# Hybrid decoder layer on 8 cores: sample steps spread over all attention steps, first gathers asked for during the gate, first scan products ahead of the in-chunk matrices

## The chip, the cores and the metric

The kernel runs on all 8 cores of one Trainium2 chip. Every core does the same program on its own data: one prompt of 2048 positions and 4 samples of one position each. The metric is the device time of the slowest core in microseconds. The kernel before took 1498.47 us, the median of three runs.

## The reference, cut to what matters

One decoder layer. A projection gives q, k, v and u. Head group A attends with two softmax maps per head, prompt and samples apart; head group B is a complex diagonal state-space scan of u with a gelu and a gate; both go through one output projection, and a gated convolution FFN follows.

```
s = einsum('bqhcd,bkhcd->bchqk', q, k) * ATT_HEAD_DIM ** -0.5     # 4 heads, c = 2 maps
p = softmax(where(mask, s, NEG_INF));  pd = p[:, 0] - lam * p[:, 1]
o = rmsnorm(einsum('bhqk,bkhe->bqhe', pd, v))
# samples: the same over 8192 cached positions, found by a page table
k_past = cache_k[i][page_table];  v_past = cache_v[i][page_table]
# head group B
h = associative_scan(lambda_bar, B_bar u);  y = gelu(Re(C h) + D u);  z = y * sigmoid(y @ w_glu)
x = x + concat(o, z) @ w_o;   x = x + conv_ffn(rmsnorm(x))
```

## The kernel before, in words

Each core runs four stages, with a barrier of all engines between them (`stage_end`, L68): the entry (norm, projection, rotary; to about 220 us of the span), the scan stage of head group B (220 to 400 us), the attention stage (400 to 880 us) and the output stage with the FFN (880 us to the end). The change touches the second and third.

**Scan stage** (`ssm_stage`). Sixteen chunks of channels go through a loop. PE projects a chunk's inputs into PSUM tile `pb` (`pe_in`, L700); DVE turns and scans them (`dve_scan`, L712 to L722); POOL turns them back into `hb` (`pool_turn`, L730 to L735); PE makes the output `py` from `hb`, the weights `wC` and the in-chunk matrices `KK` (`pe_out`, L748 to L754); DVE adds the skip term (`dve_skip`, L760), ScalarE the gelu. Ahead of the loop stand `pe_matrices`, which transposes `bT` into the weights `wB` (L650) and then multiplies the in-chunk matrices `pkk` (L661, 128 matmuls in 8 groups, each evicted by ScalarE into `KK` at L639), and the samples' products `pbs` (L788). PE comes to the first `pb` only behind them. DVE first builds `wC` (L429 to L433) and tables of angles (L677 to L679, the third of these in the loop, behind the first skip). After the loop the result goes to DRAM and back by SP's queue (`y_scr`, `uTd`, `ys_scr`, `uS`, L768 to L777) to change its layout, and the gate follows: PE L834, ScalarE sigmoid L846, DVE product L854.

**Attention stage** (`attn_stage`). The prompt is 160 steps (head, block of 512 queries, block of 128 keys) in 16 groups of 4, 8, 12 or 16 steps. In a step PE makes the two maps' scores for the next step (`pe_qk`, L1120, on the diagonal also L1126), ScalarE takes their exponential (L1182), and PE multiplies with the values (`pe_av`, L1138). At the end of a group, counted from its last step L, ScalarE copies the sums out (L1171), DVE combines the maps at step L+1 (`dve_combine`, L1228 to L1234), ScalarE squares the result (L1202) and DVE takes the mean at L+3 (L1214), POOL takes the root at L+3 (L1209), DVE scales at L+4 (L1221), and PE transposes it at L+5.

The samples' attention runs in between. The cache of a sample is 16 pieces of keys and 16 of values, 1 MB each in DRAM, gathered by POOL's indirect DMA into four buffers `s_kt` (L111) and four `s_vb` (L1039; cast to bf16). A key piece costs DVE a product (L120) and a reduction (L121), and then its buffer is free; a value piece costs PE four matmuls into `s_pso` (L1098). The first sample's keys are gathered and reduced in the entry stage (`kt_early`), so 48 key pieces and 64 value pieces remain. When a sample's keys are complete, ScalarE takes the exponential (L1083) and DVE normalizes into `s_pdz` (L1069 to L1079) before its first value piece can be used. `ORDER` lists these 112 sample steps: value, key, value, key, and the last sample's 16 value steps alone at the end. `slot_of` puts sample step number k into attention step number k:

```
slot_of = dict(enumerate(ORDER))
```

so steps 0 to 111 each carry one and steps 112 to 159 none. Every engine follows this order, since each engine's program is written step by step. On POOL the gather of piece T waits for the use of piece T-4 in the same buffer (`k_red` for keys, `s_v` for values). POOL's first instructions of the stage are the loads of `wob` (L1627, 8 DMAs for the output stage), then three gathers of values and three of keys, then a memset of `s_pdz` (L1033).

## Time and profile before

| | us |
|---|---|
| median of three runs | 1498.47 |
| runs | 1496.1, 1572.95, 1498.47 |
| profiled execution: time | 1499.31 |
| profiled execution: span of core 2, the slowest | 1497.7 |
| spans of the other cores | 1482.2 to 1493.8 |

Engine busy shares over the span are PE 70%, DVE 59%, ACT 37%, POOL 24%. The chain that ended last is by engine PE 35%, DMA 27%, DVE 17%; its largest single entry is the gathers of keys (`s_kt<-cache_k`, 15%). These shares are averages over stages with different limits, so the stages are read one by one. All times below are from the start of core 2's span. PEclk is the granted TensorE clock, 1.0 being 2.4 GHz and 0.5 being 1.2 GHz.

### The profile page before, as it was taken

To read this page: it belongs to the slowest core of one execution; us is meant where nothing else is said; L and a number is where in the kernel's file an instruction comes from. 1 tells how busy PE (TensorE), PEld (TensorE's weight loads), DVE (VectorE), ACT (ScalarE), POOL (GpSimd) and SP (SyncE) were. 2 spreads that over 40 slices of the span, in tenths; PEclk is the share of its full clock that TensorE was granted. 3 is DMA by queue.
4 is the path that set the end of the run, shared out by engine and by line. 5 is a ranking of instruction groups with operands and counts; after the bars stand their busy time and mean duration, and the time that the engine had idled before them with its cause. 6 is when DMAs were issued, how large, how long until landed. Compare 5 with 4: busy or idle time off the path is not lost.

```text
span 1497.7 us, 18305 instructions; the slowest of 8 cores (1482.2 to 1497.7 us)
## 1 busy us (share of the span) xinstructions
PE 1055.2 (70%) x6114; PEld 522.7 (35%) x6152; DVE 889.3 (59%) x1258; ACT 548.0 (37%) x1115; POOL 357.1 (24%) x344
## 2 busy tenths in 40 slices
PE   1698933333446656566676637679999999999998
PEld 0244422221113222233224413334545454544443
DVE  3488896996458878799612115556666666632222
ACT  2366623321324334344348703223333333321111
POOL 1333232676235545565220000000010000000000
PEclk9899965555757776776689859989999999999999
DMA  7977514022399999999890045522244223013331
GB/s 128 254 224 242 200 39 102 0 57 62 43 216 256 254 239 259 248 251 255 170 153 1 1 99 172 174 95 50 50 74 76 50 50 63 1 59 113 112 113 57
DMA packets 68834, 189.58 MB, mean 127 GB/s; under 512 B 14548, under 2 KB 29396, under 8 KB 60552
## 3 DMA queue, kind: packets, MB, share of 16 engines
q0 software_dynamic: 30656, 124.79, 37.4%
q1 hardware_dynamic: 38088, 63.62, 13.7%
q8 instruction: 52, 0.85, 0.2%
q14 instruction: 38, 0.31, 0.1%
HBM read 216.49 MB, written 29.62 MB: 164 GB/s over the span
## 4 chain that ended last, share of the span: by engine, by line
PE 35%; DMA 27%; DVE 17%; issue 9%; ACT 5%; POOL 4%; SPq 2%; POOLq 1%; DVEq 0%; ACTq 0%
DMA s_kt<-cache_k,s_idx 15%; PE opx L1505 11%; PE opx L1432 9%; PE opx L1427 6%; DMA xscr<-oxt 5%; PE fpa L1427 3%; DMA xt<-xp 3%; DVE s_sc L121 2%; DMA s_vb<-cache_v,s_idx 2%; DVE s_kt L120 2%; ACT eE L1182 1%; DMA winb<-w_in 1%; DMA bufT<-sconv 1%; PE psS L1120 1%; ACT cbuf L1443 1%
## 5 line engine op out<-in xcount | busy, mean ns | idle before, releaser
L1182 ACT ACTIVATE eE<-psS 128x512 bf16<-128x512 f32 (+3 forms) x320 | 153.1, 532 | 129.2 <-PE psS L1126 62.2
L1432 PE MATMUL opx<-hn2T,wup 128*128 128x410 bf16 (+1 forms) x880 | 171.8, 337 | 13.7 <-DVE mT L1472 8.5
L1098 PE MATMUL s_pso<-s_vb,s_pdz 128*16 128x512 bf16 x256 | 92.1, 498 | 105.2 <-DMA s_vb<-cache_v,s_idx 96.7
L1505 PE MATMUL opx<-wdb,mT 128*128 128x512 bf16 (+1 forms) x733 | 162.4, 382 | 3.4 <-DVE mT L1472 2.7
L120 DVE TENSOR_TENSOR s_kt<-s_kt,s_qbc 128x2048 f32<-128x2048 f32 x48 | 109.9, 2289 | 48.4 <-DMA s_kt<-cache_k,s_idx 45.7
L1427 PE MATMUL opx<-hn2T,wup 128*128 128x412 bf16 (+1 forms) x592 | 116.7, 339 | 0.0
L1432 PEld LDWEIGHTS opx<-hn2T,wup 128*128 128x128 bf16 x880 | 79.7, 97 | 98.8 <-issue 44.7
L1138 PE MATMUL psO<-vA,eE 128*128 128x129 bf16 x1088 | 113.3, 258 | 0.4 <-ACT eE L1182 0.2
L1120 PE MATMUL psS<-qkT 64*128 64x512 bf16 (+3 forms) x320 | 70.6, 433 | 60.6 <-ACT eE L1182 42.9
L121 DVE TENSOR_REDUCE s_sc<-s_kt 128x32 f32<-128x2048 f32 x48 | 109.7, 2286 | 1.6
L1039 POOL DMA_INDIRECT s_vb<-cache_v,s_idx x64 | 87.7, 1371 | 86.7 <-PE s_pso L1098 69.2
L1505 PEld LDWEIGHTS opx<-wdb,mT 128*128 128x128 bf16 (+1 forms) x748 | 72.9, 98 | 92.9 <-issue 5.4
L1443 ACT ACTIVATE cbuf<-opx,f_cvb,f_cvw 128x410 f32<-128x410 f32 (+1 forms) x74 | 51.3, 693 | 145.7 <-PE opx L1427 145.7
L1138 PEld LDWEIGHTS psO<-vA,eE 128*128 128x128 bf16 x1088 | 81.6, 115 | 59.5 <-issue 59.3
L1404 POOL DMA_DIRECT2D wup<-w_up x22 | 11.8, 545 | 373.3 <-PE opx L1432 363.4
L1464 DVE SCALAR_TENSOR_TENSOR cbuf<-opx,f_cvw,cbuf 128x410 f32<-128x410 f32 (+1 forms) x74 | 47.6, 643 | 70.3 <-ACT cbuf L1443 70.3
L111 POOL DMA_INDIRECT s_kt<-cache_k,s_idx x48 | 67.9, 1414 | 73.3 <-DVE s_sc L121 43.2
L1361 PE MATMUL opx<-wob,mixT 128*128 128x512 bf16 (+1 forms) x264 | 64.1, 395 | 21.8 <-DVE oxt L1379 13.3
L1520 DVE TENSOR_TENSOR dxt<-dxt,opx 128x1024 f32<-128x1024 f32 (+1 forms) x17 | 20.7, 1220 | 94.4 <-PE opx L1505 94.4
L1098 PEld LDWEIGHTS s_pso<-s_vb,s_pdz 128*16 128x16 bf16 x256 | 21.7, 100 | 149.3 <-issue 141.0
L1427 PEld LDWEIGHTS opx<-hn2T,wup 128*128 128x128 bf16 x592 | 57.5, 97 | 46.8 <-issue 1.3
L1512 ACT ACTIVATE djunk<-dxt 128x1024 bf16<-128x1024 f32 (+1 forms) x17 | 18.0, 1056 | 140.5 <-DVE dxt L1520 140.5
(278 smaller groups left out, 1763.4 us busy)
## 6 DMA issues: line engine op xcount, KB each, us to landing
wup<-w_up POOLq DMA_DIRECT2D x22, 512.0 KB, 8.6
xt<-xp SPq DMA_DIRECT2D x16, 512.0 KB, 7.8
oxt<-xp SPq DMA_DIRECT2D x16, 512.0 KB, 4.5
xscr<-oxt SPq DMA_DIRECT2D x16, 512.0 KB, 5.3
dxt<-xscr SPq DMA_DIRECT2D x16, 512.0 KB, 3.3
o_yp<-dxt SPq DMA_DIRECT2D x16, 512.0 KB, 2.6
wdb<-w_down POOLq DMA_DIRECT2D x22, 256.0 KB, 11.0
winb<-w_in POOLq DMA_DIRECT2D x4, 1024.0 KB, 13.1
```

The costliest lines, as they stand in the source:

```text
L111: g.pool.indirect_dma_start(out=bufs[T % 4][:].rearrange("p a b -> p (a b)"), out_offset=None, in_=g.cache_k, in_offset=bass.IndirectOffse ...
L120: g.dve.tensor_tensor(out=kt[:], in0=kt[:], in1=qb[:].unsqueeze(1).to_broadcast([128, 4, 512]), op=ALU.mult)._wait_ge(g.k_kt[T % 4], 16 * ...
L121: g.dve.reduce_sum(out=g.sc[:, jj * 4:(jj + 1) * 4, :], in_=kt[:].rearrange("p t (a d) -> p t a d", d=64), axis=AX.X)._wait_ge(g.k_prod, T ...
L1039: pool.indirect_dma_start(out=vb_[T % 4][:].rearrange("p a b -> p (a b)"), out_offset=None, in_=g.cache_v, in_offset=bass.IndirectOffsetOn ...
L1098: m = pe.matmul(pso[:, :], lhsT=pdz[:, jj * 4 + t4].rearrange("p h s -> p (h s)"), rhs=vb_[T % 4][:, t4, :], start=(T == 0 and t4 == 0), s ...
L1120: a = pe.matmul(psS[(2 * m + c) % 3][:, qlo:512], lhsT=kT[64 * c:64 * c + 64, h, kb * 128:(kb + 1) * 128], rhs=qT[64 * c:64 * c + 64, h, Q ...
L1138: a = pe.matmul(accO(i), lhsT=eE[(2 * m + c) % 4][:, qt * 128:(qt + 1) * 128], rhs=vA[:, kb, h, :], start=first, stop=(kb == 4 * QB + qt), ...
L1182: act.activation(out=eE[i % 4][:, qlo:512], in_=psS[i % 3][:, qlo:512], func=AF.Exp, scale=0.125)._wait_ge(s_qk, i + 1).then_inc(s_ex, 1)
L1427: m = pe.matmul(pa[x % 3][:, :nb + 2], lhsT=wup[0][w % 2][:, kc, k * 128:(k + 1) * 128], rhs=hn2T[:, kc, c0:c0 + nb + 2], start=(kc == 0), ...
L1432: m = pe.matmul(pg[x % 2][:, :nb], lhsT=wup[1][w % 2][:, kc, k * 128:(k + 1) * 128], rhs=hn2T[:, kc, 2 + c0:2 + c0 + nb], start=(kc == 0), ...
L1443: act.activation(out=cbuf[x % 3][:, :nb], in_=pa[x % 3][:, 2:2 + nb], func=AF.Identity, scale=cvw[:, 2, fc:fc + 1], bias=cvb[:, fc:fc + 1] ...
L1505: m = pe.matmul(px[i % 2][:n, hf, :], lhsT=mT[:, fc, c0:c0 + n], rhs=wdb[:, fc, hf * 512:(hf + 1) * 512], start=(fc == 0), stop=(fc == NFC ...
```

## The change

Three edits.

1. The 112 sample steps are spread over all 160 attention steps: sample step k goes to attention step k*160//112, so that 10 attention steps carry 7 sample steps. The last of them, a value step, is at step 158. POOL now asks for piece T+4 instead of T+3 at the step of piece T, since one more piece is asked for ahead of the loop. PE gets a wait for the transposes' evictions (`s_mx`) before it writes `pz`, which shares a bank with them.
2. Four gathers of values and four of keys are asked for at the end of POOL's part of the scan stage, behind the last `pool_turn`, before the gate, and so ahead of the barrier and of the `wob` loads. The buffers `s_kt` and `s_vb` are laid over `wC`, `KK` and the tables of angles, so POOL first waits for the last `py`, the last `hb` and the copies of the tables' last columns.
3. `pe_matrices` is cut in two: `pe_weights` (the transposes) and `pe_within` (the in-chunk matrices). Between them now stand the samples' products and the first two chunks' `pe_in`.

```diff
+def pool_gather_v(g, T):
+    if T >= 4:
+        g.pool.wait_ge(g.v_done, T - 3)
+    g.pool.indirect_dma_start(out=g.vb[T % 4][:]..., in_=g.cache_v,
+                              in_offset=...g.idx[:, T // 16, T % 16:T % 16 + 1]...).then_inc(g.v_in[T % 4], 16)
...
         wB = F("wB", [128, 16, 2, 2, 128], BF16)
+        g.buf_at = up32(g.nc.sbuf_base)
+        g.kt = [at("s_kt%d" % j, [128, 4, 512], F32, g.buf_at + 8192 * j) for j in range(4)]
+        g.vb = [at("s_vb%d" % j, [128, 4, 512], BF16, g.buf_at + 32768 + 4096 * j) for j in range(4)]
...
         def pe_all():
-            pe_matrices()
+            pe_weights()
+            pe.wait_ge(s_wB, 8)
             pe_samples_in()
             pe.wait_ge(s_u8, 512)
-            pe.wait_ge(s_wB, 8)
-            pe_in(0)
+            pe_in(0), pe_in(1)
+            pe_within()
             for n in range(16):
-                if n < 15:
+                if 1 <= n < 15:
                     pe_in(n + 1)
...
                 pool_turn(n)
+            pool.wait_ge(s_py, 16)
+            pool.wait_ge(s_el, 8)
+            pool.wait_ge(s_h, 16)
+            for T in range(4):
+                pool_gather_v(g, T), pool_gather_k(g, 16 + T, g.kt)
...
-        slot_of = dict(enumerate(ORDER))
+        slot_of = {k * len(STEPS) // len(ORDER): x for k, x in enumerate(ORDER)}
...
         def pool_params():
-            for T in range(3):
-                pool_gather_v(T), pool_gather_k(g, 16 + T, kt_)
             pool.memset(pdz[:], 0.0).then_inc(s_pm, 1)
...
             if kind == "k":
-                if T + 3 < 64:
-                    pool_gather_k(g, T + 3, kt_)
+                if T + 4 < 64:
+                    pool_gather_k(g, T + 4, kt_)
...
-                if T + 3 < 64:
-                    pool_gather_v(T + 3)
+                if T + 4 < 64:
+                    pool_gather_v(g, T + 4)
...
-        def pe_sample(kind, s_, jj):
+        def pe_sample(m, kind, s_, jj):
...
             if jj == 0:
+                turned = sum(l + 5 < m for l in last_m)
+                if turned:
+                    pe.wait_ge(s_mx, turned)
```

Line numbers shift in the changed kernel (L120 becomes L128, L1214 becomes L1232, and so on).

What stands on DVE around the first end of a group in the attention stage, before: key pieces are L120 and L121, the combination L1228 to L1234, the mean L1214, the scaling L1221.

```order
L121 TENSOR_REDUCE s_sc<-s_kt1 128x32
L1228 RECIPROCAL arz<-osb0 128x8
L1229 TENSOR_SCALAR arz<-arz,lam 128x4
L1230 TENSOR_TENSOR at1<-osb0,arz 128x512
L1231 TENSOR_TENSOR at2<-osb0,arz 128x512
L1234 TENSOR_TENSOR aof<-at1,at2 128x512
L120 TENSOR_TENSOR s_kt2<-s_kt2,s_qbc1 128x2048
L121 TENSOR_REDUCE s_sc<-s_kt2 128x32
L1214 TENSOR_SCALAR ass<-ass 128x4
L120 TENSOR_TENSOR s_kt3<-s_kt3,s_qbc1 128x2048
L121 TENSOR_REDUCE s_sc<-s_kt3 128x32
L1221 SCALAR_TENSOR_TENSOR aob<-aof,ass,gs 128x128 x4
```

The same place now (combination L1246 to L1252, mean L1232, scaling L1239):

```order
L129 TENSOR_REDUCE s_sc<-s_kt1_1857 128x32
L1246 RECIPROCAL arz<-osb0 128x8
L1247 TENSOR_SCALAR arz<-arz,lam 128x4
L1248 TENSOR_TENSOR at1<-osb0,arz 128x512
L1249 TENSOR_TENSOR at2<-osb0,arz 128x512
L1252 TENSOR_TENSOR aof<-at1,at2 128x512
L1232 TENSOR_SCALAR ass<-ass 128x4
L128 TENSOR_TENSOR s_kt2_1858<-s_kt2_1858,s_qbc1 128x2048
L129 TENSOR_REDUCE s_sc<-s_kt2_1858 128x32
L1239 SCALAR_TENSOR_TENSOR aob<-aof,ass,gs 128x128 x4
```

The key piece between the combination and the mean is gone from there, so the mean follows the combination directly.

POOL at the passage from the scan stage to the attention stage, before: the last turned chunk `hb1`, the loads of `wob`, then gathers of values (`s_vb`) and keys (`s_kt`).

```order
L735 TENSOR_TENSOR hb1<-uA_1852,uB_1853 128x256
L1627 DMA wob_53<-w_o 128x1024 x8
L1039 DMA s_vb0<-cache_v,s_idx 128x2048
L111 DMA s_kt0<-cache_k,s_idx 128x2048
L1039 DMA s_vb1<-cache_v,s_idx 128x2048
```

The same passage now:

```order
L749 TENSOR_TENSOR hb1<-uA_1852,uB_1853 128x256
L119 DMA s_vb0_1860<-cache_v,s_idx 128x2048
L112 DMA s_kt0_1856<-cache_k,s_idx 128x2048
L119 DMA s_vb1_1861<-cache_v,s_idx 128x2048
L112 DMA s_kt1_1857<-cache_k,s_idx 128x2048
L119 DMA s_vb2_1862<-cache_v,s_idx 128x2048
L112 DMA s_kt2_1858<-cache_k,s_idx 128x2048
L119 DMA s_vb3_1863<-cache_v,s_idx 128x2048
L112 DMA s_kt3_1859<-cache_k,s_idx 128x2048
L1645 DMA wob_53<-w_o 128x1024 x8
```

Eight gathers moved from behind the barrier and the `wob` loads to ahead of both.

PE ahead of the scan loop, before: transposes `pT`, in-chunk matrices `pkk`, samples' products `pbs`, first chunks' products `pb`.

```order
L650 MATMUL pT<-idb,bT 128x128 x64
L661 MATMUL pkk<-wC,bT 32x256 x128
L788 MATMUL pbs<-u8s,wB 128x4 x32
L700 MATMUL pb<-u_1859,wB 128x256 x8
L748 MATMUL py<-hb,wC 128x256
```

The same place now:

```order
L662 MATMUL pT<-idb,bT 128x128 x64
L802 MATMUL pbs<-u8s,wB 128x4 x32
L714 MATMUL pb<-u_1867,wB 128x256 x8
L675 MATMUL pkk<-wC,bT 32x256 x128
L762 MATMUL py<-hb,wC 128x256
```

The in-chunk matrices moved behind the samples' products and the products of chunks 0 and 1.

## Rows read from the trace of the kernel before

**Rows 1.** Windows: stretch, us, busy (x) of PE, PEld, DVE, ACT, POOL, clock, DMA, GB/s
```profile
433.00:733.00 300.00, 186.65 (x1141) 86.24 (x1139) 258.11 (x210) 119.99 (x309) 152.92 (x105) 0.72 1.02 250
...
733.00:787.00 54.00, 39.60 (x234) 16.68 (x234) 8.62 (x24) 21.28 (x48) 12.42 (x13) 0.76 0.82 132
787.00:855.00 68.00, 49.30 (x474) 30.99 (x472) 14.77 (x40) 56.94 (x145) 4.05 (x4) 0.90 0.01 1
```

**Rows 2.** The page's part 5, costliest groups: the two sample operations
```profile
L1098 PE MATMUL s_pso<-s_vb,s_pdz 128*16 128x512 bf16 x256 | 92.1, 498 | 105.2 <-DMA s_vb<-cache_v,s_idx 96.7
...
L120 DVE TENSOR_TENSOR s_kt<-s_kt,s_qbc 128x2048 f32<-128x2048 f32 x48 | 109.9, 2289 | 48.4 <-DMA s_kt<-cache_k,s_idx 45.7
```

**Rows 3.** Timeline, DVE, attention stage
```profile
432.90 2.29 DVE L120 TENSOR_TENSOR s_kt<-s_kt,s_qbc 128x2048 f32<-128x2048 f32 x1 [13.86 <-DMA s_kt<-cache_k,s_idx]
...
443.38 0.19 DVE L1228 RECIPROCAL arz<-osb 128x8 f32<-128x8 f32 x1
...
445.80 2.29 DVE L120 TENSOR_TENSOR s_kt<-s_kt,s_qbc 128x2048 f32<-128x2048 f32 x1
...
527.85 2.29 DVE L121 TENSOR_REDUCE s_sc<-s_kt 128x32 f32<-128x2048 f32 x1
...
536.22 2.29 DVE L120 TENSOR_TENSOR s_kt<-s_kt,s_qbc 128x2048 f32<-128x2048 f32 x1 [0.17 <-DVE s_pdz L1079]
...
731.03 2.29 DVE L121 TENSOR_REDUCE s_sc<-s_kt 128x32 f32<-128x2048 f32 x1
...
808.58 0.17 DVE L1214 TENSOR_SCALAR ass<-ass 128x4 f32<-128x4 f32 x1 [2.22 <-ACT ajunk L1202]
809.93 1.14 DVE L1221 SCALAR_TENSOR_TENSOR aob<-aof,ass,gs 128x128 bf16<-128x128 f32 x4 [1.19 <-POOL ass L1209]
```

**Rows 4.** Timeline, PE, attention: start us, us, instruction, [idle before <-releaser]
```profile
442.42 1.87 PE L1098 MATMUL s_pso<-s_vb,s_pdz 128*16 128x512 bf16 x4 [3.35 <-DMA s_vb<-cache_v,s_idx]
444.22 1.05 PE L1138 MATMUL psO<-vA,eE 128*128 128x129 bf16 x8
445.20 0.61 PE L1120 MATMUL psS<-qkT 64*128 64x512 bf16 x2
...
785.32 1.02 PE L1098 MATMUL s_pso<-s_vb,s_pdz 128*16 128x512 bf16 x4 [0.55 <-DMA s_vb<-cache_v,s_idx]
...
788.01 0.39 PE L1120 MATMUL psS<-qkT 64*128 64x512 bf16 x2 [0.22 <-ACT eE L1182]
...
789.16 0.39 PE L1120 MATMUL psS<-qkT 64*128 64x512 bf16 x2 [0.20 <-ACT eE L1182]
...
854.12 0.39 PE L1138 MATMUL psO<-vA,eE 128*128 128x129 bf16 x2 [0.17 <-ACT eE L1182]
```

**Rows 5.** Chain that ended last, before the gate: start us, us, what
```profile
368.24 2.62 DMA y_scr<-u
...
376.61 2.00 DMA uS<-ys_scr
378.85 4.83 PE py L834 x12
```

**Rows 6.** DMA issues, 868 to 908 us: KB each, us to landing
```profile
wup<-w_up POOLq DMA_DIRECT2D x4, 512.0 KB, 15.8
...
bufT<-sconv SPq DMA_DIRECT2D x1, 88.0 KB, 17.9
```

**Rows 7.** Timeline, PE and then DVE, start of the scan's loop
```profile
247.30 1.05 PE L661 MATMUL pkk<-wC,bT 128*32 128x256 bf16 x16 [17.64 <-DVE wC L433]
...
260.27 1.05 PE L661 MATMUL pkk<-wC,bT 128*32 128x256 bf16 x16 [0.80 <-ACT KK L639]
...
262.38 0.29 DVE L802 TENSOR_TENSOR hs<-hs,pbs 128x128 f32<-128x128 f32 x1 [11.05 <-PE pbs L788]
...
273.43 1.22 DVE L677 TENSOR_TENSOR et<-trow,col 128x1024 f32<-128x1024 f32 x1
```

**Rows 8.** Timeline, POOL, attention stage
```profile
457.80 2.74 POOL L1039 DMA_INDIRECT s_vb<-cache_v,s_idx  x1 [0.30 <-issue]
```

More of the change, by code:

```diff
@@ L82, in sample_setup @@
     g.k_in, g.k_idx, g.k_qscr, g.k_qb, g.k_prod, g.k_red = (g.sem("k_" + k) for k in ("in", "idx", "qscr", "qb", "prod", "red"))
+    g.v_in, g.v_done = [g.sem("v_in%d" % j) for j in range(4)], g.sem("v_done")
     g.k_kt = [g.sem("k_kt%d" % j) for j in range(4)]
@@ L112, in pool_gather_k @@
                               in_offset=bass.IndirectOffsetOnAxis(ap=g.idx[:, T // 16, T % 16:T % 16 + 1], axis=0)).then_inc(g.k_kt[T % 4], 16)
+def pool_gather_v(g, T):
+    if T >= 4:
+        g.pool.wait_ge(g.v_done, T - 3)
+    g.pool.indirect_dma_start(out=g.vb[T % 4][:].rearrange("p a b -> p (a b)"), out_offset=None, in_=g.cache_v,
+                              in_offset=bass.IndirectOffsetOnAxis(ap=g.idx[:, T // 16, T % 16:T % 16 + 1], axis=0)).then_inc(g.v_in[T % 4], 16)
 def dve_key(g, T, bufs, qb, s_qb, v_qb):
@@ L555, in ssm_stage @@
         etc, ets = F("etc", [128, 8, 256]), F("ets", [128, 8, 256])
+        assert g.nc.sbuf_base - g.buf_at >= 49152
         et1 = at("et1", [128, 4, 256], F32, g.top_at)
@@ L639, in act_weights, with pe_weights @@
                 act.activation(out=KK[:, 2 * k:2 * k + 2, :], in_=pkk[:], func=AF.Copy)._wait_ge(s_pkk, k + 1).then_inc(s_KK, 1)
-        def pe_matrices():
+        def pe_weights():
             pe.wait_ge(s_bT, 16)
@@ L651, in pe_matrices, with pe_within @@
                 t.then_inc(s_pT, 1)
+        def pe_within():
             pe.wait_ge(s_zero, 3)
@@ L952, in attn_stage @@
         eE = [F("eE%d" % j, [128, 512], BF16) for j in range(4)]
-        osb = [F("osb%d" % j, [128, 8, 129]) for j in range(2)]
         t1, t2, of = F("at1", [128, 4, 128]), F("at2", [128, 4, 128]), F("aof", [128, 4, 128])
@@ L960, in attn_stage @@
         m0 = F("s_m0", [128, 1])
-        kt_ = [F("s_kt%d" % j, [128, 4, 512]) for j in range(4)]
-        vb_ = [F("s_vb%d" % j, [128, 4, 512], BF16) for j in range(4)]
+        kt_, vb_ = g.kt, g.vb
         qbc = [F("s_qbc%d" % j, [128, 512]) for j in range(2)]
@@ L971, in attn_stage @@
         sob = F("s_ob", [NSC, 4, 128], BF16)
+        assert g.nc.sbuf_base <= g.buf_at, (g.nc.sbuf_base, g.buf_at)
+        g.sb("s_bufs", [128, (g.buf_at + 49152 - up32(g.nc.sbuf_base)) // 4], F32, st_)
+        osb = [F("osb%d" % j, [128, 8, 129]) for j in range(2)]
         s_par, s_lam, s_lex, s_parok, s_neg = (g.sem("a_" + k) for k in ("par", "lam", "lex", "parok", "neg"))
@@ L977, in attn_stage @@
         s_sel = g.sem("a_sel")
-        s_vb = [g.sem("a_vb%d" % j) for j in range(4)]
+        s_vb, s_v = g.v_in, g.v_done
         s_qb = [g.sem("a_qb%d" % j) for j in range(2)]
-        s_sx, s_z, s_pz, s_pdz, s_pm, s_v = (g.sem("a_" + k) for k in ("sx", "z", "pz", "pdz", "pm", "v"))
+        s_sx, s_z, s_pz, s_pdz, s_pm = (g.sem("a_" + k) for k in ("sx", "z", "pz", "pdz", "pm"))
         STEPS = [(gi, kb) for gi in range(16) for kb in range(4 * (gi % 4) + 4)]
@@ L1030, in pool_params @@
         def pool_params():
-            for T in range(3):
-                pool_gather_v(T), pool_gather_k(g, 16 + T, kt_)
             pool.memset(pdz[:], 0.0).then_inc(s_pm, 1)
-        def pool_gather_v(T):
-            if T >= 4:
-                pool.wait_ge(s_v, T - 3)
-            pool.indirect_dma_start(out=vb_[T % 4][:].rearrange("p a b -> p (a b)"), out_offset=None, in_=g.cache_v,
-                                    in_offset=bass.IndirectOffsetOnAxis(ap=g.idx[:, T // 16, T % 16:T % 16 + 1], axis=0)).then_inc(s_vb[T % 4], 16)
         def pool_sample(kind, s_, jj):
@@ L1147, in pe_prompt @@
                 if m in slot_of:
-                    pe_sample(*slot_of[m])
+                    pe_sample(m, *slot_of[m])
                 pe_av(m)
```

## The prediction

> **What bounds the kernel now.** I read the windows by stage first, then the groups with their idle times, then the timelines of PE and DVE in the attention stage, last the chain around the gate. From 433 to 733 us the DMA share is 1.02 at 250 GB/s, while PE is busy 187 of 300 us and DVE 258 [rows 1]: the gathers set the pace. The waits say the same: PE waited 96.7 us in all for gathered values and DVE 45.7 us for gathered keys, 13.86 us of it for the first [rows 2, 3]. One key piece with its value piece takes (731.03 + 2.29 - 432.90) / 48 = 6.26 us [rows 3], and the prompt's attention gets two steps in that time. Then come the last sample's values alone, to 786.3 us (785.32 + 1.02) [rows 4]. From there to 854.5 us (854.12 + 0.39) 48 attention steps run with the DMA share at 0.01 [rows 1, 4]. Those 68 us of prompt work have no gather beside them, and 300 us of gathers have PE idle beside them. That is what the spreading can use. The reader should also see that DVE has little room in the 300 us: 86% busy.
>
> **The change part by part.**
>
> *Spreading.* Nothing is removed; the 48 bare steps move under the gathers, 10 steps to 7 sample steps, so 2.86 steps to a pair. The question is what is next behind DMA. Three bounds for the phase of 48 key pieces:
>
> DMA: four pairs are in hand at its start, 44 x 6.26 = 275 us.
>
> PE: four value matmuls 1.87 us and a step 1.05 + 0.61 us at the lower level (1.2 GHz), so 1.87 + 2.86 x 1.66 = 6.6 us a pair, 317 us in all. At the upper level it is 1.02 us, and a step 1.15 us from one score product to the next (789.16 - 788.01), so 4.3 us, 207 us in all [rows 4]. The mean clock was 0.72 [rows 1], between the two: some 270 us.
>
> DVE: 48 x (2.29 + 2.29) = 220 us for the keys. Now 14 group ends fall into the phase (10 before): 14 x 2.42 us combination (445.80 - 443.38), 14 x 0.17 mean, 14 x 1.14 scaling = 52 us. Three normalizations of 6.1 us (536.22 - 527.85 - 2.29) = 18 us [rows 3]. And a stall that was hidden: before, a key piece stood on DVE between the combination and the mean, and ScalarE squared beside it. In the new order of DVE the mean follows directly in 11 of 14 groups (in one of them a normalization is in between), and it then waits as it does in the bare steps, 2.22 us on ScalarE: 10 x 2.22 = 22 us. In the other three the scaling follows the mean directly and waits for POOL's root, 3 x 1.19 = 4 us [rows 3]. Together 220 + 52 + 18 + 26 = 316 us. DVE is the latest of the three, so the bound passes from DMA to DVE.
>
> To 316 I add 5 us for places where PE or ScalarE is not there yet when DVE arrives: 321 us. No row shows this tight a coupling; the ends are 300 us (the phase as it was, all stalls hidden) and 348 us (each of the 10 exposed means waits twice as long, and 10 us more of PE's lag). I take the value next to the sum of rows.
>
> The last sample's values: from the last key (733.3 us) to the last value product (786.3 us) were 53.0 us, with 16 steps beside them and DMA at 0.82 [rows 1, 3, 4]. Now 23 steps are beside them, 7 x 1.15 = 8 us more on PE, part of it in waits for values like the 0.55 us before the last one [rows 4]. I take 4 us more, 57 us; bounds 53 to 61. One or two steps follow the last value, 2 us, then the same closing work as before. The added wait on PE before `pz` holds back what stands behind it, the score and value products of that step; it asks for an eviction several steps old at four places, so I price it at nothing, 1 us each if ScalarE is late.
>
> *Gathers during the gate.* In the attention stage the first key product waited 13.86 us for DMA, so DVE was ready at 419.0 us [rows 3]. With four pieces of each kind in SBUF it can start then. But the gathers are asked for about 2 us before SP writes `y_scr` and reads it back, and this chain (368.24 to 378.85 us) is what the gate waits for [rows 5]. Eight gathers are 4 x 6.26 = 25 us of full DMA. If the small loads get through only when the gathers have run out, they land at about 368 + 25 + 3 = 396 us, and the gate starts 17 us later. If they share freely it is about 3 us. The nearest row is the small load `bufT` in the output stage: 88 KB beside four 512 KB loads of POOL's queue took 17.9 us, when the big ones (15.8 us) were through; it also stood behind larger loads of its own queue, so it is an upper end rather than a likeness [rows 6]. I take 17 us, bounds 3 and 22. Then keys start at 419 + 17 = 436 us instead of 432.9: asked for earlier, used later. The `wob` loads move behind the gathers and lie beside the normalization of the first sample; nothing waits for them in this stage.
>
> The Trainium skill's page "DMA: Bandwidth & Descriptors", section "Queues, rings and completion order", says that a DMA engine takes its queues in turn, a packet from each. By that rule SP's thirteen transfers alternate with the eight gathers, the gathers are through before the last of them, and the delay is again near 17 us; no run here shows it yet.
>
> *First scan products.* DVE waited 11.05 us, until 262.38, while PE made the in-chunk matrices (247.30 to 261.3, 14 us) [rows 7]. Now the first two scans fill that time. But the first `py` needs `KK`, so the matrices stay on the path: they start some 4 to 7 us later, behind the samples' and the first chunks' products, and end at 265 to 268 us. ScalarE's next table of angles stands behind their evictions, and DVE's next piece of the table (273.43 us before) waits for it [rows 7]. Bounds: 4 us gained, 1 us lost. I take 1.5 us gained, since little of the 11 us survives behind the matrices.
>
> **Sum.** Keys end at 436 + 321 = 757 us (733.3 before), the values at 757 + 57 = 814, the last value product of the prompt at 816 us instead of 854.5: 38.5 us less. With 1.5 us of the scan stage 40 us. The profiled execution took 1499.3 us, so 1459.3; it lies 0.8 us above the median of the runs, so 1459 us (2.7% less).
>
> **The rivals.**
>
> *The gate is hardly delayed* (3 us instead of 17): 14 us less, 1445 us. For it: SP's loads are small. Against it: rows 6.
>
> *DVE's new stalls are hidden or DMA still bounds*, 300 us for the keys: 21 us less, 1438 us. For it: DMA was the bound with share 1.02 [rows 1]. Against it: nothing stands on DVE in the new order that could cover the squares.
>
> *POOL's issuing becomes the bound.* A gather issued beside a key product took 2.74 us with 0.30 us before it [rows 8]. If both gathers of a pair cost that, 6.1 us, and the roots and waits make it 7 us, the keys take 48 x 7 = 336 us, 15 us more: 1474 us. Against it: POOL was busy 153 of 300 us [rows 1]. The Trainium skill's "GPSIMD Engine Reference", section "Key points", says that GpSimd shares its SBUF interfaces with VectorE and contends with instructions of two SBUF inputs, which a key product is; by that rule the long gathers stay, and rows 8 agree.
>
> *PE and DVE wait for each other in turn: slower.* At a group's end ScalarE stops at the squares until DVE has combined, PE stops behind ScalarE, and DVE then stops at the mean; idle PE falls to 1.2 GHz, where ten steps with their 3.5 value pieces cost 10 x 1.66 + 3.5 x 1.87 = 23 us [rows 4]. If 6 us of these lie open on DVE's path in each of 13.7 such stretches, the keys take 316 + 82 = 398 us: 1536 us. The point from which it decides is 361 us for the keys (3.3 us open per stretch), where the gain of 40 us is gone. Against it: PE needs some 270 us at the clock it had, beside 316 on DVE, so it should mostly be ahead.
>
> *The steps are spread but nothing is won*, because the time saved at the end returns whole in the key phase (361 us by another mix of the above): about 1498 us.
>
> **How the numbers follow.** Forecast 0.52 (its own range 1448 to 1474), gate hardly delayed 0.15, no new stalls 0.12, POOL 0.09, nothing won 0.07, slower 0.05. About 2%, 30 us, is what a measurement of this kernel can tell from no change; that line is at 1468.5 us. Of the forecast some seven tenths lie below it, of the next two cases all, of POOL's a third: 0.66 faster. Slower by over 2% is 0.05, the rest 0.29. The range 1434 to 1490 us takes in the bounds of the gate's delay (1445 to 1464 alone) and of the key phase (300 to 348 us, 1438 to 1486 alone).
>
> **What would show it.** Right: gate's first matmul near 396 us, with `y_scr` reads landing late; first key product without a wait, near 436; over the key phase DVE busy above 90%, DMA share clearly below 1, PEclk near 0.8, means that wait about 2 us on ScalarE; from the last value product to the last prompt product 2 us instead of 68. Wrong: DMA share still 1.0 with DVE waiting for keys; a gate at 380 us; or DVE idle 3 us and more before combinations and means, with PE named as what ended it.

## The result and the profile after

The changed kernel takes 1449.49 us (median of four runs, 1448.41 to 1527.99) beside 1497.28 us of the kernel before in the same rounds: a ratio of 0.969, 95% interval 0.966 to 0.971, faster. The profiled execution took 1449.11 us, its span 1447.2 us on core 7. In some runs of these kernels two or more of the eight cores show a lower clock and the run is 10 to 80 us longer, which widens some medians and ranges; the kernels below are therefore set beside each other by their profiled executions, whose cores agree in clock, and experiment 9, where two cores do not, is read over all its cores.

Windows of the changed kernel, columns as in [rows 1]: first the phase of the 48 key pieces, then the last sample's values.

```profile
438.00:749.00 311.00, 210.14 (x1560) 106.39 (x1560) 271.34 (x252) 170.35 (x439) 173.98 (x109) 0.79 0.95 233
749.00:802.00 53.00, 39.32 (x296) 18.92 (x296) 8.45 (x24) 26.67 (x61) 12.49 (x13) 0.90 0.73 120
```

The 68 us with the DMA share at 0.01 [rows 1] are gone: nothing stands between the second window and the closing work. The key phase is 10 us longer than before, DMA has fallen from 1.02 to 0.95, and DVE is busy 87% of it.

The two sample operations in the page's part 5 of the changed kernel, beside [rows 2]:

```profile
L1116 PE MATMUL s_pso<-s_vb,s_pdz 128*16 128x512 bf16 x256 | 78.1, 435 | 21.3 <-DVE s_pdz L1093 11.2 <-DMA s_vb<-cache_v,s_idx 10.1
...
L128 DVE TENSOR_TENSOR s_kt<-s_kt,s_qbc 128x2048 f32<-128x2048 f32 x48 | 109.6, 2283 | 0.5 <-DVE s_pdz L1093 0.5
```

DVE waited 45.7 us for gathered keys before and does not wait for one now; PE's 96.7 us for values are 10.1. What DVE waits for instead is in its groups by line, key phase of the changed kernel:

```profile
L1239 DVE SCALAR_TENSOR_TENSOR aob<-aof,ass,gs 128x128 bf16<-128x128 f32 x53 | 15.1, 345 | 12.4 <-POOL ass L1227 12.4
...
L1232 DVE TENSOR_SCALAR ass<-ass 128x4 f32<-128x4 f32 x14 | 2.4, 170 | 20.6 <-ACT ajunk L1220 20.6
```

These are the scaling, which waits for POOL's root, and the mean, which waits for ScalarE's squares. DVE's timeline shows both, and the ends of the phase, beside [rows 3]:

```profile
438.42 2.29 DVE L128 TENSOR_TENSOR s_kt<-s_kt,s_qbc 128x2048 f32<-128x2048 f32 x1 [0.17 <-DVE s_pdz L1093]
...
449.28 0.69 DVE L1252 TENSOR_TENSOR aof<-at 128x512 f32<-128x512 f32 x1
451.98 0.17 DVE L1232 TENSOR_SCALAR ass<-ass 128x4 f32<-128x4 f32 x1 [2.01 <-ACT ajunk L1220]
452.06 2.29 DVE L128 TENSOR_TENSOR s_kt<-s_kt,s_qbc 128x2048 f32<-128x2048 f32 x1
...
710.76 0.16 DVE L1232 TENSOR_SCALAR ass<-ass 128x4 f32<-128x4 f32 x1
714.94 1.14 DVE L1239 SCALAR_TENSOR_TENSOR aob<-aof,ass,gs 128x128 bf16<-128x128 f32 x4 [4.03 <-POOL ass L1227]
...
746.74 2.29 DVE L129 TENSOR_REDUCE s_sc<-s_kt 128x32 f32<-128x2048 f32 x1
```

The first key product no longer waits 13.86 us for a gather, and yet it comes at 438.42, 5.5 us later than before. The phase ends at 749.03 (746.74 + 2.29): 310.6 us. The place where a mean follows its combination directly has ten waits like the 2.01 us, the place where a scaling follows its mean directly three like the 4.03 us. What the scaling at 714.94 waits for stands in POOL's timeline (in these lines the gathers are the time POOL spends asking for them):

```profile
711.62 0.94 POOL L112 DMA_INDIRECT s_kt<-cache_k,s_idx  x1 [4.47 <-DVE s_sc L129]
712.83 0.95 POOL L119 DMA_INDIRECT s_vb<-cache_v,s_idx  x1 [0.27 <-issue]
713.80 1.04 POOL L1227 TENSOR_TENSOR ass<-ass,ahalf 128x4 f32<-128x4 f32 x1
```

Two gathers stand ahead of the root in POOL's program, and the first of them (piece T+4) waits for the reduction that DVE ended just before the mean. The root itself takes 1.04 us.

PE's timeline has the end of the samples, beside [rows 4]:

```profile
800.57 1.03 PE L1116 MATMUL s_pso<-s_vb,s_pdz 128*16 128x512 bf16 x4
801.53 0.52 PE L1156 MATMUL psO<-vA,eE 128*128 128x129 bf16 x6
```

The last value product ends at 801.60 and the prompt's last one at 802.05, where it was 854.51: 52.5 us earlier, of which the whole time shows 50.2 (1499.31 - 1449.11).

The chain before the gate, beside [rows 5], and the DMA issues from 360 to 400 us (KB each, median us to landing):

```profile
363.57 3.88 DMA y_scr<-u
...
378.02 18.18 DMA uS<-ys_scr
396.45 4.99 PE py L848 x12
```

```profile
uTd<-y_scr SPq DMA_DIRECT2D x8, 64.0 KB, 19.5
s_vb<-cache_v,s_idx POOLq DMA_INDIRECT x4, 15.8
s_kt<-cache_k,s_idx POOLq DMA_INDIRECT x4, 18.0
uS<-ys_scr SPq DMA_DIRECT2D x4, 1.0 KB, 21.7
```

`uS` is 1 KB and took 2.00 us before; beside eight gathers it takes 18.18 us on the chain and lands with the last of them: in the trace the last gather lands at 395.3 us and the last `uS` at 396.2. From the issue of `y_scr` to the gate it is 32.9 us, where it was 10.6.

The start of the scan's loop, PE and then DVE, beside [rows 7]:

```profile
252.00 1.06 PE L675 MATMUL pkk<-wC,bT 128*32 128x256 bf16 x16
...
264.98 1.05 PE L675 MATMUL pkk<-wC,bT 128*32 128x256 bf16 x16 [0.80 <-ACT KK L651]
```

```profile
267.68 0.75 DVE L774 SCALAR_TENSOR_TENSOR yf<-u,dco,py 128x512 f32<-128x512 bf16 x1 [7.55 <-PE py L768]
270.08 1.22 DVE L691 TENSOR_TENSOR et<-trow,col 128x1024 f32<-128x1024 f32 x1 [1.65 <-ACT etc L701]
```

The matrices start 4.7 us later and end at 266.0 us; DVE waits 7.55 us behind two finished scans instead of 11.05 us ahead of them, and its next table starts 3.4 us earlier.

### The profile page after: what moved, and what is told of

Read it like the earlier page. It is cut to its first block, busy times and chain, and to the rows that moved or that the text cites. A ratio compares the mean times of both kernels' runs of the same rounds, so it can differ in the third digit from the quotient of the medians.

```text
span 1447.2 us, 18349 instructions; the slowest of 8 cores (1428.8 to 1447.2 us)
## 1 busy us (share of the span) xinstructions
PE 1027.9 (71%) x6152; PEld 512.5 (35%) x6152; DVE 885.6 (61%) x1258; ACT 547.2 (38%) x1115; POOL 370.1 (26%) x344
## 4 chain that ended last, share of the span: by engine, by line
PE 37%; DVE 24%; DMA 14%; issue 10%; ACT 6%; POOL 5%; SPq 3%; POOLq 1%; DVEq 0%; ACTq 0%
PE opx L1523 11%; PE opx L1450 9%; PE opx L1445 6%; DVE s_kt L128 5%; DMA xscr<-oxt 5%; DVE s_sc L129 4%; PE fpa L1445 3%; POOL ass L1227 2%; DMA xt<-xp 2%; DMA s_vb<-cache_v,s_idx 2%; PE s_pso L1116 1%; DMA winb<-w_in 1%; DMA uS<-ys_scr 1%; DMA bufT<-sconv 1%; ACT ajunk L1220 1%
## 5 line engine op out<-in xcount | busy, mean ns | idle before, releaser
L1138 PE MATMUL psS<-qkT 64*128 64x512 bf16 (+3 forms) x320 | 65.8, 402 | 80.6 <-ACT eE L1200 64.8
L128 DVE TENSOR_TENSOR s_kt<-s_kt,s_qbc 128x2048 f32<-128x2048 f32 x48 | 109.6, 2283 | 0.5 <-DVE s_pdz L1093 0.5
L1422 POOL DMA_DIRECT2D wup<-w_up x22 | 11.8, 546 | 375.0 <-PE opx L1450 365.2
L112 POOL DMA_INDIRECT s_kt<-cache_k,s_idx x48 | 86.4, 1799 | 78.8 <-DVE s_sc L129 65.1
L1156 PE MATMUL psO<-vA,eE 128*128 128x129 bf16 x1088 | 104.9, 243 | 0.7
L1156 PEld LDWEIGHTS psO<-vA,eE 128*128 128x128 bf16 x1088 | 75.0, 108 | 53.2 <-issue 52.9
L119 POOL DMA_INDIRECT s_vb<-cache_v,s_idx x64 | 70.5, 1101 | 90.0 <-PE s_pso L1116 73.2
L1116 PE MATMUL s_pso<-s_vb,s_pdz 128*16 128x512 bf16 x256 | 78.1, 435 | 21.3 <-DVE s_pdz L1093 11.2
L1490 DVE TENSOR_TENSOR mT<-cbuf,opx 128x410 bf16<-128x410 f32 (+1 forms) x110 | 62.9, 572 | 0.6 <-ACT cbuf L1466 0.5
```

The source lines that it names most:

```text
L112: g.pool.indirect_dma_start(out=bufs[T % 4][:].rearrange("p a b -> p (a b)"), out_offset=None, in_=g.cache_k, in_offset=bass.IndirectOffse ...
L119: g.pool.indirect_dma_start(out=g.vb[T % 4][:].rearrange("p a b -> p (a b)"), out_offset=None, in_=g.cache_v, in_offset=bass.IndirectOffse ...
L128: g.dve.tensor_tensor(out=kt[:], in0=kt[:], in1=qb[:].unsqueeze(1).to_broadcast([128, 4, 512]), op=ALU.mult)._wait_ge(g.k_kt[T % 4], 16 * ...
L1116: m = pe.matmul(pso[:, :], lhsT=pdz[:, jj * 4 + t4].rearrange("p h s -> p (h s)"), rhs=vb_[T % 4][:, t4, :], start=(T == 0 and t4 == 0), s ...
L1138: a = pe.matmul(psS[(2 * m + c) % 3][:, qlo:512], lhsT=kT[64 * c:64 * c + 64, h, kb * 128:(kb + 1) * 128], rhs=qT[64 * c:64 * c + 64, h, Q ...
L1156: a = pe.matmul(accO(i), lhsT=eE[(2 * m + c) % 4][:, qt * 128:(qt + 1) * 128], rhs=vA[:, kb, h, :], start=first, stop=(kb == 4 * QB + qt), ...
```

## The experiments

The theory in hand: spreading brings the whole gain, DVE with its two exposed waits paces the keys, and the early gathers cost the gate about what they give the keys. The table has times in us: of the profiled execution, and in its trace the gate's first matmul, the first key product, the length of the key phase, and the end of the prompt's last value product. Experiment 9 has its own lines below, and no experiment has the number 7.

| kernel | time | gate | first key | key phase | last product |
|---|---|---|---|---|---|
| before | 1499.3 | 378.9 | 432.9 | 300.4 | 854.5 |
| changed | 1449.1 | 396.5 | 438.4 | 310.6 | 802.1 |
| 1: before + spreading | 1441.7 | 378.5 | 431.9 | 309.7 | 794.6 |
| 2: changed, not spread | 1492.4 | 398.2 | 439.3 | 290.9 | 849.2 |
| 3: changed, scan as before | 1452.9 | 400.3 | 441.9 | 310.7 | 807.9 |
| 4: gathers behind the gate's loads | 1434.1 | 372.6 | 424.0 | 311.0 | 789.8 |
| 5: two pairs during the gate | 1439.7 | 384.3 | 426.1 | 316.7 | 795.7 |
| 6: means on POOL | 1431.5 | 395.7 | 437.2 | 296.6 | 786.5 |
| 8: half the reduction | 1432.1 | 398.9 | 443.9 | 294.1 | 792.3 |
| 10: three pairs, means, late `wob` | 1409.7 | 373.0 | 418.4 | 297.4 | 770.5 |
| 11: no early pair, means, late `wob` | 1412.8 | 373.8 | 415.0 | 304.7 | 774.5 |
| 12: late `wob` alone | 1446.3 | 396.9 | 433.0 | 313.0 | 801.7 |
| 13: two pairs, means, late `wob` | 1407.1 | 373.1 | 414.3 | 298.2 | 767.2 |

**1. The kernel before with the spreading alone.**

```diff
-        slot_of = dict(enumerate(ORDER))
+        slot_of = {k * len(STEPS) // len(ORDER): x for k, x in enumerate(ORDER)}
...
+                    pe.wait_ge(s_mx, turned)
```

> The kernel before with the spreading alone (sample step k at attention step k*160//112, and PE's wait before pz); gathers and scan order as before. Theory (the spreading carries the whole gain, the early gathers give nothing): gate and first key product stay where they were, 433 us, keys take the 311 us that they took in the changed kernel and end at 744, last value and last prompt product at 797 us instead of 854.5: some 57 us less, about 1441 us, below the changed kernel. Rival (the pieces in hand at the start are what keeps DVE from waiting for keys): DVE waits for the first keys and then runs behind the gathers, keys take 325 us, 14 more than in the changed kernel: about 1456 us.

1445.78 us (1438.92 to 1450.08), ratio to before 0.966 (0.960 to 0.972). The theory's row: last product at 794.6, 7.5 us ahead of the changed kernel. DVE's timeline and its groups by line from 431 to 742 us:

```profile
431.90 2.29 DVE L120 TENSOR_TENSOR s_kt<-s_kt,s_qbc 128x2048 f32<-128x2048 f32 x1 [12.77 <-DMA s_kt<-cache_k,s_idx]
```

```profile
L120 DVE TENSOR_TENSOR s_kt<-s_kt,s_qbc 128x2048 f32<-128x2048 f32 x48 | 109.7, 2285 | 20.0 <-DMA s_kt<-cache_k,s_idx 19.6 <-DVE s_pdz L1079 0.3
```

Of the 19.6 us for gathered keys 12.77 are the first wait, before the phase starts. The rest, 6.9 us, stands in place of scalings' waits (3.7 us here, 12.4 in the changed kernel), and the phase is as long as with four pairs in hand. POOL asks for piece T+3 here, which need not wait for the reduction just ended, so the root is not behind a gather: the three scalings that follow their mean wait 1.22 us each instead of 4.03. The two other edits together cost 7.5 us by the profiled executions; the medians, 1445.78 and 1449.49 us, lie nearer, and the intervals of the two ratios overlap.

**2. The changed kernel with the steps unspread** (the line above turned back).

> The changed kernel with sample step k back at attention step k; early gathers and scan order as changed. Theory: first key product near 438 us without a wait; four pairs are in hand, so the gathers pace only 44 pairs of 6.26 us, keys end near 720 instead of 733, and 48 bare steps of 68 us follow: 8 to 13 us less than before, about 1488 us. Rival (the pieces in hand are worth nothing behind a gate 17 us later): 300 us of keys from 438, so 738: about 1503 us. In both the distance from the last value to the last prompt product is again near 68 us.

1500.24 us (1489.51 to 1508.74), ratio 1.001 (0.997 to 1.005): the same. The profiled execution, 1492.4 us, is 6.9 us below that of the kernel before, which is less than the ten runs differ among themselves. Keys ended at 730.2, halfway between the two expectations, and 67.9 us of bare steps followed the last value product at 781.3. So four pairs in hand shorten a phase paced by gathers by 9.5 us, less than 4 x 6.26, and the later gate takes 6.4 of them back at the first key.

**3. The changed kernel with the scan's products in the old order.**

```diff
             pe_weights()
+            pe_within()
...
-            pe_in(0), pe_in(1)
-            pe_within()
+            pe_in(0)
```

> The changed kernel with the scan's first products back behind the in-chunk matrices. Theory after the trace of the changed kernel (the scan's loop ends 4.7 us earlier by the new order): last y_scr is issued near 368 us again and the time is 4 to 5 us more than the changed kernel's, about 1454 us. Rival (the prediction's 1.5 us, the rest being spread between executions): 1451 us, and last y_scr near 365 us.

1453.03 us (1452.03 to 1489.92), and the last `y_scr` issued at 367.05 instead of 363.57: 3.5 us for the new order of the scan, between the two expectations and nearer to the first. The means over the eight cores, 364.8 and 361.3 us, differ by 3.5 too.

**4. The early gathers behind the gate's loads.**

```diff
             pool.wait_ge(s_h, 16)
+            pool.wait_ge(s_yT, 36 * 16)
             for T in range(4):
```

> The changed kernel with POOL waiting for the gate's loads (yT and yS) before its eight early gathers. Theory (the loads of the gate stood among the gathers' packets): the loads land in 2 to 4 us, gate's first matmul near 374 us instead of 396, gathers land beside the gate's 21 us, first key product near 416 us without a wait for keys, all later times 22 us earlier: about 1427 us. Rival (the loads are late by something else, such as SP's own issuing): gate near 396 again and the first keys later still, 1449 us or more. Rival (gathers beside the gate slow the gate or come late): gate near 374, first key product later than 425: 1436 us or more.

1438.99 us (1433.07 to 1444.69), ratio 0.962 (0.956 to 0.968). The gate starts at 372.6, 24 us earlier, 22 of them from `y_scr` on: what held it was the gathers. The gate itself takes 21.3 us with gathers beside it and 21.6 in the kernel before, so they do not slow it. But the first key product comes at 424.0, 8 us later than the theory has it. The chain shows where:

```profile
376.45 27.20 POOLq L73
...
405.46 11.66 DMA s_m<-mask
```

L73 is the drain in the stage's closing barrier. DVE had the gate's last product at 393.9 us, and POOL's drain held all engines until 403.65; the last gather had landed at 403.1. Then the parameters took 11.7 us beside the `wob` loads. So the profiled time, 1434.1 us, lies between the theory and the second rival.

**5. Two pairs during the gate instead of four** (`range(2)`, and the other two pairs ahead of the memset of `s_pdz`).

> The changed kernel with two pairs of gathers asked for during the gate instead of four; the other two pairs are asked for behind the barrier and the wob loads. Theory (the gate's small loads get through when the gathers have run out, so the delay goes with the amount of gathers): the gate's first matmul comes 8 to 11 us earlier than in the changed kernel, near 387 us, first key product near 428 us, about 1440 us. Rival (a delay of one size, whatever the number of gathers): gate near 396 us, first key product 438 us, about 1449 us.

1439.74 us (one run). Chain before the gate and DMA issues:

```profile
363.74 2.63 DMA y_scr<-u
377.24 6.81 DMA uS<-ys_scr
384.30 3.59 PE py L848 x8
```

```profile
uTd<-y_scr SPq DMA_DIRECT2D x8, 64.0 KB, 12.8
uS<-ys_scr SPq DMA_DIRECT2D x4, 1.0 KB, 10.6
```

From `y_scr` to the gate 20.6 us: 10.0 more than undisturbed, where four pairs made 22.3. The delay goes with the amount of gathers, as the theory has it. The key phase is 6 us longer than in the changed kernel: with two pairs in hand DVE waits 5.9 us for keys.

**6. The means on POOL**, ahead of the root, with DVE's mean taken out.

```diff
         def pool_root(x, n):
+            pool.tensor_scalar(out=ss[:n, 1, :], in0=ss[:n, 0, :], scalar1=1.0 / 128, ...)._wait_ge(s_sq, 4 * x + 4).then_inc(s_ms, 1)
...
-                    dve_mean(last_m.index(m - 3), 128)
```

> The changed kernel with the means of the groups' squares taken by POOL, ahead of its root, instead of by DVE; the same numbers are computed. Theory (DVE's way bounds the key phase, and its waits for ScalarE's squares are on it): 20.6 us of waits and 2.4 us of means leave DVE, and the keys' phase falls from 310.6 us to what the gathers allow, 291 us in the kernel with the steps unspread: 292 us, about 1431 us. Rival (the wait only moves to the scaling, which then waits for POOL's two operations): scalings wait 2 us and more each, key phase 305 to 312 us, about 1447 us. Rival (the gathers already bound the phase): DVE waits for keys instead, 308 us or more, 1447 us.

1437.54 us (1431.54 to 1443.51), ratio 0.958 (0.950 to 0.966). Window and DVE's groups from 438 to 730 us, within its key phase (437.2 to 733.8):

```profile
438.00:730.00 292.00, 205.65 (x1539) 104.01 (x1537) 265.10 (x235) 167.09 (x430) 147.96 (x120) 0.83 1.00 245
```

```profile
L128 DVE TENSOR_TENSOR s_kt<-s_kt,s_qbc 128x2048 f32<-128x2048 f32 x48 | 109.7, 2285 | 7.7 <-DMA s_kt<-cache_k,s_idx 7.2 <-DVE s_pdz L1093 0.5
...
L1240 DVE SCALAR_TENSOR_TENSOR aob<-aof,ass,gs 128x128 bf16<-128x128 f32 x52 | 14.7, 346 | 13.9 <-POOL ass L1228 13.9
```

The phase lost 14 us, the DMA share is 1.00, and 7.2 us of waits for keys have come back: DVE's way was the bound, and the gathers are the next one, 14 us behind. The scalings wait as before, so the wait did not merely move.

**8. The later key pieces reduced over half** (`kt[:, 0:2]` in the reduction from piece 16 on, which leaves out the sums of the other half).

> The changed kernel with DVE's reduction of the 48 later key pieces over half of each piece (the sums of the other half are left out). DVE has 48 x 1.14 = 55 us less to do. Theory (DVE bounds the key phase, the gathers come next): key phase 285 to 293 us instead of 311, DVE waits for keys again, DMA share 1.0; about 1427 us. Rival (PE with ScalarE is as late as DVE): key phase 300 us or more, DMA share below 1, few waits for keys; about 1445 us. Rival (the gathers bound already): no change, 1449 us.

1432.1 us in the profiled execution, 1500.4 in the other run. Window of its key phase, then the keys' group:

```profile
444.00:738.00 294.00, 212.12 (x1560) 106.59 (x1560) 221.45 (x251) 170.55 (x439) 166.20 (x109) 0.80 1.00 244
```

```profile
L128 DVE TENSOR_TENSOR s_kt<-s_kt,s_qbc 128x2048 f32<-128x2048 f32 x48 | 109.8, 2288 | 27.4 <-DMA s_kt<-cache_k,s_idx 26.8 <-DVE s_pdz L1093 0.5
```

With some 50 us less on DVE the phase is 294 us, 16.5 us shorter than in the changed kernel and 2.5 shorter than in experiment 6. Three ways to the gathers' own pace (291, 297, 294) agree within 6 us, and PE, whose need the prediction put at 270 us, is not the bound there either: DVE waits 26.8 us for keys, and its combinations 5.3 us for ScalarE's copies of PE's sums.

**9. Three pairs behind the gate's loads, the fourth behind the barrier** (experiment 4 with `range(3)`).

> The kernel with the early gathers behind the gate's loads, with three pairs there instead of four and the fourth behind the barrier and the wob loads. Theory (POOL's drain at the end of the stage lasts until its gathers have landed, which held the barrier 10 us behind the gate with four pairs): three pairs land near 395 us, barrier near 395 us instead of 403.7, first key product 415 to 418 us, all later times 6 to 9 us earlier than with four pairs: about 1429 us. Rival (the drain is long whatever is in flight, or the next loads of parameters are what is late): barrier near 403 us or first key product near 424 us again, about 1437 us.

1429.18 us (1426.74 to 1436.98), ratio 0.951 (0.944 to 0.957). Timeline of DVE on core 4, whose clock is as high as in the other kernels, the gate's last product and the first key product:

```profile
392.66 0.15 DVE L870 TENSOR_TENSOR mixT<-yf,uS 128x4 bf16<-128x4 f32 x1
410.36 2.29 DVE L128 TENSOR_TENSOR s_kt<-s_kt,s_qbc 128x2048 f32<-128x2048 f32 x1 [0.17 <-DVE s_pdz L1096]
```

Here the first key product comes 17.5 us behind the gate's last product (410.36 - 392.81). Core 4 is the best of the eight: they lie between 17.5 and 25.1 us, median 21.0, where experiment 4 has 19.9 to 30.1, median 25.9. The barrier opened 0.1 to 3.0 us behind the gate's end instead of 2.1 to 10.4. So the theory holds in direction and in the time, but on most cores three pairs still hold the barrier for a little.

**10 and 11. What adds up.** Experiment 9 with the means on POOL, and the loads of `wob` moved behind POOL's last gather of values; then the same with all four pairs behind the barrier.

> The changed kernel with three pairs of early gathers behind the gate's loads, the fourth behind the barrier, the means on POOL, and the loads of wob asked for after the last gather of values instead of ahead of the stage. Theory (three separate costs that add up: the gate's delay, the means' waits, the loads of wob beside the parameters): gate near 374 us, barrier near 396, first key product near 410 instead of 438 us, keys in 288 to 297 us, last prompt value product near 757 us instead of 802, out stage as long after it as now: about 1406 us. Rival (the costs hide each other: with the keys started earlier the gathers bound the phase): first key product near 410 us, DVE waits for keys 20 us and more, phase 310 us: about 1419 us. Rival (the late wob is not there when the output stage starts): its first product waits for it, 5 us or more of the gain lost there.

> As the kernel before it in this call, but with no gather in the gate's stage: all four pairs are asked for behind the barrier, now ahead of wob. Theory (gathers that run during the gate without holding it up are worth the start of the phase): first key product near 420 us (32.5 us behind the gate's end before, some 8 us less without wob), then the gathers pace all 48 pairs, 300 us: keys end near 720 us, about 1420 us, 14 us more than with three early pairs. Rival (early gathers are worth nothing even there, since the gathers are caught up within the phase): within 4 us of the kernel with three early pairs.

1409.33 us (1406.85 to 1420.62), ratio 0.944 (0.939 to 0.949), and 1413.61 us (1412.76 to 1425.37), ratio 0.947 (0.943 to 0.952). The first key product came 8 us later than expected in the one (the drain held the barrier to 397.8, 2.3 us behind the gate, and the parameters then took 11.9 us on the chain), and 5 earlier in the other. The last prompt value product of experiment 10 comes 13.5 us later than expected (770.5 for 757). That the time is nevertheless only 3 to 4 us above the 1406 is luck: the output stage starts 19.0 us behind that product instead of 25.6, which was not forecast.

With early gathers the keys start 3.4 us later, their phase is 7.3 us shorter, and 4 us are left of the 14 expected, so experiment 11's rival is nearer. And without any early gather, but with the `wob` loads late, the first key product of experiment 11 does not wait for its gather: it comes 19.6 us behind the gate's end, where the kernel before needed 32.4. So the wait that the early gathers were to remove goes also without them.

**12 and 13. Late `wob` alone on the changed kernel, and two pairs instead of three in experiment 10.**

> The changed kernel with the loads of wob alone moved, from the start of the attention stage to behind POOL's last gather of values. Theory (two effects of that move, seen in the kernel that also had it: POOL's drain at the end of the attention stage takes 3.6 us instead of 10.3 when a plain load and not a gather is the last DMA of its program, and the parameters land sooner): output stage 19 us behind the last value product instead of 25.6, first key product 3 to 6 us earlier, about 1438 us. Rival (the short drain came with the means on POOL or the pairs in hand): output stage 25.6 us behind the last value product, 1444 to 1449 us.

> The kernel with three pairs behind the gate's loads, means on POOL and late wob, with two pairs there instead of three. Theory (with three pairs POOL's drain lasts 3 us beyond the gate, until the gathers have landed; two pairs land before the gate ends): barrier at the gate's end, near 395.5 instead of 398.6, first key product 3 us earlier or more, near 414, keys 297 to 302 us: 1404 to 1409 us, some 2 us below three pairs. Rival (the gathers pace the phase, so that a pair less in hand costs 6 us there): 1409 to 1413 us.

Experiment 12 (one run): the parameters land sooner, first key product 5.4 us earlier, but the output stage starts 25.6 us behind the last value product as before, and the key and value phases gave back 2.4 and 2.7 us: 1446.31 us. The rival held. Experiment 13: the barrier opens with the gate, first key product at 414.3 as the theory had it, 1407.27 us (1406.21 to 1448.35), ratio 0.938 (0.935 to 0.940). This is the fastest version here, 42 us below the changed kernel and 6 below experiment 11 with no early pair; its 2 us to experiment 10 are no more than the runs of either differ.

## Why the prediction was right, and where its sizes were off

The forecast was 1459 us with 38.5 us from the attention stage and 1.5 from the scan; it is 1449. The main mechanism, the bound's passing from DMA to DVE with its means' waits, took place. The sizes, two of which were off for a reason that the prediction did not have:

- **The bound passes from DMA to DVE: right, by a small margin.** DVE's own way is 310.6 us and the gathers' pace 291 to 297 (experiments 2, 6, 8). The signs I named for it were drawn too sharply: DVE is busy 87% and not over 90%, since 36 us of its way are waits, and the DMA share is 0.95, not clearly below 1.
- **Key phase 321 us: mis-sized, 310.6.** By the timeline, from start to start: keys 217.5 (220 in the sum; product and reduction overlap a little), group ends 50.1 (52), normalizations 9.7 (18: two of 5 us fall between the first and the last key, not three of 6), means' waits 20.6 (22), scalings' waits 12.4 (4), PE's and ScalarE's lag 0.3 (5). The count of ten means and three scalings was right. The price of a scaling was not: 4.03 us and not 1.19. The root takes 1.04 us as in the row that the price came from, but the edit that asks for piece T+4 puts two gathers between DVE's mean and the root on POOL; with T+3 (experiment 1) the wait is 1.22 us. Normalizations and lag were 13.0 us too high and the scalings 8.4 too low; that these partly cancel is luck.
- **Values 57 us: mis-sized, 52.6.** The four microseconds for seven more steps were not needed: the granted clock was 0.90 where it was 0.76 [rows 1], four value matmuls take 1.03 us, and PE is busy 39 of 53 us.
- **Gate delayed by 17 us: the cause right, the size just past its upper bound.** It is 22.3 us from `y_scr` on; experiments 4 and 5 show that the gathers cause it and that it goes with their number. Eight gathers take 30 us from the first's issue to the last's landing even with the gate's loads done (experiment 4, 373.2 to 403.1), not 25. The gate still started at 396.45 as named, because `y_scr` came 4.7 us earlier than the 368 in the sum; that agreement is luck. Nor do the small loads wait until the gathers have run out: the 64 KB loads land one by one between them, the first five at 376.3, 380.7, 383.8, 387.3 and 390.7 us, with gathers at 375.0, 379.0, 382.5, 386.0, 389.3 and 392.1, and the last load (395.1) just ahead of the last gather (395.3). The Trainium skill's page "DMA: Bandwidth & Descriptors", section "Queues, rings and completion order", has a DMA engine serve its queues in turn, a packet from each. The trace agrees in that the landings take turns; it does not show the single turns. Loads of 64 KB land in 19.5 us beside four pairs, 12.8 us beside two and 3.1 us in the kernel before.
- **"Asked for earlier, used later": right, and worse than priced.** I had the keys start 3 us later for it, and did not draw the conclusion that the edit might as well be left out: with the scan order held, spreading with the early gathers ends 13.3 us later than spreading alone (807.9 against 794.6, experiments 3 and 1; 11.2 us in the whole time). The 13.86 us that DVE waited for its first gather were not the gathers' own time: with `wob` out of their way they land before DVE is ready (experiment 11).
- **First scan products 1.5 us: 3.5.** The matrices end at 266.0, inside the 265 to 268; the table behind them still comes 3.4 us earlier, since two scans are done by then. I kept too little of the 11 us.
- **The added wait on PE: nothing,** as priced: PE was idle 0.8 us in all ahead of the four samples' first `pz` products.
- **Last value to last prompt product 2 us: 0.45.**

Along the sum: keys start 2.4 us late (438.4 for 436), key phase 10.4 less, values 4.4 less, the last step 1.5 less: 816 - 13.9 = 802.1, what the trace has. The time is only 10.2 us below the forecast, since the forecast took the scan's 1.5 us off behind this sum, and what follows the last product took 2.2 us longer than before (647.1 for 644.8).

The rivals: DMA still the bound at 300 us did not happen, but its figure is about the next floor (experiments 6 and 10, 297). POOL's issuing is not the bound: in the key phase its key gathers waited 65.1 us for DVE's reductions. It is felt all the same in the three scalings above, 8.5 us in all. PE and DVE did not wait for each other: the combinations waited 0.3 us in all.

## What to carry to other kernels

When a bare stretch of compute is moved under a transfer-bound one, add up the next engine's way in its new order, waits between neighbours included, and look there for the second gain: here ten waits of 2 us for the squares were worth 14 us. A prefetch that shares the DMA engines with small loads on the path is paid for by those loads, 22 us here; ask for it behind them, and only as much as lands before the next barrier. Price a prefetch by the wait that it removes, less what the consumer would have waited for anyway, and first look at what stands ahead of it in its queue: here a load that nobody needed yet. And when a request moves to an earlier place in an engine's program, look at what stands behind it there: a request that must wait for a buffer holds up the small operation behind it.

## What the runs showed of the hardware

POOL's drain at a stage's end lasts until its gathers have landed: in experiment 4 the last lands at 403.1 us and the barrier opens at 403.65. Over the eight cores the barrier opened 2.1 to 10.4 us behind the gate with four pairs (experiment 4), 0.1 to 3.2 with three (experiments 9 and 10) and 0.1 with two (experiment 13).

POOL's root takes up to three times as long when it begins during DVE's key product. Timeline of POOL in the changed kernel, in experiment 6 beside a reduction, and in the kernel before, where the root begins 0.05 us ahead of a key product (475.91):

```profile
452.24 3.02 POOL L1227 TENSOR_TENSOR ass<-ass,ahalf 128x4 f32<-128x4 f32 x1 [1.45 <-DVE ass L1232]
```

```profile
451.09 1.05 POOL L1228 TENSOR_TENSOR ass<-ass,ahalf 128x4 f32<-128x4 f32 x1
```

```profile
475.87 1.05 POOL L1209 TENSOR_TENSOR ass<-ass,ahalf 128x4 f32<-128x4 f32 x1 [3.87 <-DVE ass L1214]
```

The first starts with DVE's product at 452.06 and ends 0.91 us behind that product's end. Over all cores of the kernel before, the changed one and experiments 1, 2, 6 and 8, 271 roots begin during a key product, and all end 0.90 to 0.92 us behind it, however late they began; 52 begin up to 1.02 us ahead of one and take 1.03 to 1.05 us, as without one. So the root that comes second waits the product out. The Trainium skill's "GPSIMD Engine Reference", section "Key points", has GpSimd contend with VectorE's instructions of two SBUF inputs, which the key product is and the reduction is not; the rows agree.

At the end of the attention stage POOL's drain is on the chain with 10.27 us in the kernel before and in the changed one, long after its last gather, and with 3.58 us in experiments 10, 11 and 13, which have the means on POOL and the late `wob`. Neither alone does it (experiments 6 and 12). Why is open; it is 6.7 us of drain.
